# The experts' second matrices moved and multiplied in halves by contraction rows

### What does this kernel compute?

```python
def hier_moe(u, w_grp, b_grp, w_exp, b_exp, w1, w3, w2):
    ...
    gate = jax.nn.one_hot(g_sel[:, 0], N_GROUPS, dtype=jnp.float32)[:, :, None] * exp_w[:, None, :]
    out = jnp.zeros_like(t)
    for gi in range(N_GROUPS):
        hid = jax.nn.silu(jnp.einsum('td,edf->tef', t, w1[gi])) * jnp.einsum('td,edf->tef', t, w3[gi])
        hid = hid * gate[:, gi, :, None].astype(hid.dtype)
        out = out + jnp.einsum('tef,efd->td', hid, w2[gi])
    return out.reshape(b, s, d)
```

### What was edited?

The request for w2 of a quad is split in two: rows f = 0 of the four experts (512 KB each, 4 KB per partition where it was 8 KB), then rows f = 1. TensorE waits for the first rows with `w2_full` and for the second with `w2_rest`. The four `down_part` calls are taken rows by rows, and a new semaphore, `w2_free`, marks the end of the products with the first rows; the next quad's first rows are requested on it, the second rows on `w2_used` as before. In the last quad the order of the pieces and of the products stays, but its first rows are requested on `w2_free`.

```diff
+            def load_w2_rows(s, e, f):
+                load_part(w2_slots[e][:, 1024 * f:1024 * f + 1024], w2[4 * s + e, :, f:f + 1, :],
+                          S["w2_rest" if f else "w2_full"])
+
             def load_w2(s, e):
-                load_part(w2_slots[e], w2[4 * s + e, :, :, :], S["w2_full"])
+                for f in range(2):
+                    load_w2_rows(s, e, f)
...
                     for e in range(4):
                         load_w1(s + 1, e)
+                sp.wait_ge(S["w2_free"], done)
+                for e in range(4):
+                    load_w2_rows(s, e, 0)
                 sp.wait_ge(S["w2_used"], done)
                 if s + 1 < QUADS:
                     for e in range(4):
-                        load_w2(s, e)
+                        load_w2_rows(s, e, 1)
                     sp.wait_ge(S["w3_used"], done)
                     for e in range(4):
                         load_w3(s + 1, e)
-            for f, at, size, done in ((0, 0, 1024, "w2_full"), (1, 0, 512, "w2_rest"), (1, 512, 512, "w2_last")):
+            for half, done in ((0, "w2_rest"), (1, "w2_last")):
                 for e in range(4):
-                    load_part(w2_slots[e][:, 1024 * f + at:1024 * f + at + size],
-                              w2[4 * QUADS - 4 + e, :, f:f + 1, at:at + size], S[done])
+                    load_part(w2_slots[e][:, 1024 + 512 * half:1536 + 512 * half],
+                              w2[4 * QUADS - 4 + e, :, 1:2, 512 * half:512 * half + 512], S[done])
...
                     pe.wait_ge(S["w2_full"], 64 * s + 64)
                     pe.wait_ge(S["turned_done"], i + 2)
-                    if s + 1 < QUADS:
-                        pe.wait_ge(S["xe_done"], i * 2 + 3)
-                        for f in range(2):
-                            last = down_part(0, f)
-                        last.then_inc(S["y0_ready"], 1)
-                        pe.wait_ge(S["xe_done"], i * 2 + 4)
-                        for f in range(2):
-                            last = down_part(1, f)
-                        last.then_inc(S["w2_used"], 1)
-                    else:
-                        pe.wait_ge(S["xe_done"], i * 2 + 4)
-                        for half in range(2):
-                            down_part(half, 0)
-                        pe.wait_ge(S["w2_rest"], 64)
-                        down_part(0, 1).then_inc(S["y0_ready"], 1)
+                    pe.wait_ge(S["xe_done"], i * 2 + 3)
+                    down_part(0, 0)
+                    pe.wait_ge(S["xe_done"], i * 2 + 4)
+                    down_part(1, 0).then_inc(S["w2_free"], 1)
+                    pe.wait_ge(S["w2_rest"], 64 * s + 64)
+                    down_part(0, 1).then_inc(S["y0_ready"], 1)
+                    if s + 1 == QUADS:
                         pe.wait_ge(S["w2_last"], 64)
-                        down_part(1, 1).then_inc(S["w2_used"], 1)
+                    down_part(1, 1).then_inc(S["w2_used"], 1)
```

More of the change, by code:

```diff
@@ L314, in program @@
             r_stat r_rstd rows_ready r_row0 r_out res_ready m_ready sq2_done u_done cols_mm cols_done crow_mm crow_done lg_ready lg_max lg_exp lg_m2 lg_e2 mask_ready pos_ready trips_ready
-            sel_ready gsel_ready xe_ready xe_done w1_used res_in tables_done w3_used w2_used w2_full w2_rest w2_last gain_in silu_done hid_done turn_ready turned_done y0_ready y0_scaled y1_scaled y0_done y1_done y0_low y1_low
+            sel_ready gsel_ready xe_ready xe_done w1_used res_in tables_done w3_used w2_free w2_used w2_full w2_rest w2_last gain_in silu_done hid_done turn_ready turned_done y0_ready y0_scaled y1_scaled y0_done y1_done y0_low y1_low
             sums_ready squared root_ready places_set gained out_scaled
```

### Where does the old version spend its time?

The page is one execution under the profiler, slowest core; times in us unless marked ns, Lnnn a source line. Parts: engine busy times, 40 slices in busy tenths (PEclk is TensorE's granted clock), DMA queues, the critical chain, the costliest instruction groups (busy, mean ns, idle before and its releaser), DMA issues. The chain is left out here.

```text
span 1193.4 us, 18900 instructions
## 1 busy us (share of the span) xinstructions
PE 1112.0 (93%) x7747; PEld 922.7 (77%) x7747; DVE 711.0 (60%) x1073; ACT 502.5 (42%) x857; POOL 53.1 (4%) x94
## 2 busy tenths in 40 slices
PE   7898899999999999999999999999999999869567
PEld 5887699999879987999997878988887866536334
DVE  4487877787776667787787726746455742312113
ACT  4567534334355554434445524445544322212113
POOL 5000000100000000000100000000000000000000
PEclk9999999999999999999998999999999999979789
DMA  9943368877845433987863652455646699999996
GB/s 275 294 157 106 107 213 284 299 269 277 280 141 179 140 107 106 312 288 283 292 250 126 150 161 86 125 199 161 211 141 244 268 417 398 377 376 370 417 421 252
DMA packets 122480, 285.22 MB, mean 239 GB/s; under 512 B 11773, under 2 KB 72442, under 8 KB 110752
## 3 DMA queue, kind: packets, MB, share of 16 engines
q1 hardware_dynamic: 112480, 249.29, 58.6%
q0 software_dynamic: 9920, 34.80, 8.8%
HBM read 281.87 MB, written 2.20 MB: 238 GB/s over the span
## 5 line engine op out<-in xcount | busy, mean ns | idle before, releaser
L1963 DVE TENSOR_TENSOR w_lo<-ring,w_hi 128x1024 fp32r<-128x1024 f32 (+1 forms) x272 | 319.5, 1211 | 94.6 <-ACT w_hi L1481 85.2
L1481 ACT ACTIVATE w_hi<-ring 128x1024 fp32r<-128x1024 f32 (+1 forms) x272 | 277.7, 1050 | 155.3 <-PE acc L664 130.9
L662 PE MATMUL pp<-x_hi,w_hi 128*128 128x256 f32 x896 | 258.1, 288 | 5.4 <-DVE w_lo L1963 3.4
L664 PE MATMUL pp<-x_hi,w_lo 128*128 128x256 f32 x896 | 254.2, 284 | 0.0
L663 PE MATMUL pp<-x_lo,w_hi 128*128 128x256 f32 x896 | 254.1, 284 | 0.0
L662 PEld LDWEIGHTS pp<-x_hi,w_hi 128*128 128x128 f32 x896 | 172.2, 192 | 12.8 <-issue 7.8
L663 PEld LDWEIGHTS pp<-x_lo,w_hi 128*128 128x128 f32 x896 | 172.4, 192 | 1.4 <-issue 0.2
L664 PEld LDWEIGHTS pp<-x_hi,w_lo 128*128 128x128 f32 x896 | 172.3, 192 | 0.0
L662 PE MATMUL acc<-w_hi,x_hi 128*128 128x512 f32 (+2 forms) x320 | 127.6, 399 | 5.3 <-DVE x_lo L1948 4.1
L664 PE MATMUL acc<-w_hi,x_lo 128*128 128x512 f32 (+2 forms) x320 | 123.3, 385 | 0.0
L663 PE MATMUL acc<-w_lo,x_hi 128*128 128x512 f32 (+2 forms) x320 | 123.2, 385 | 0.0
(11 more groups left out here) (381 smaller groups left out, 1714.2 us busy)
## 6 DMA issues: line engine op xcount, KB each, us to landing
ring<-in_w_up_dram SPq DMA_DIRECT2D x32, 1024.0 KB, 5.5
ring<-in_w_down_dram SPq DMA_DIRECT2D x32, 1024.0 KB, 6.5
exp_ring<-in_w_dram SPq DMA_DIRECT2D x32, 1024.0 KB, 12.5
stage<-in_w_ada_dram POOLq DMA_DIRECT2D x48, 512.0 KB, 6.3
ring<-in_w_in_dram SPq DMA_DIRECT2D x24, 1024.0 KB, 5.4
big<-in_w_dram SPq DMA_DIRECT2D x15, 1024.0 KB, 17.6
ring<-in_w_in_a_dram SPq DMA_DIRECT2D x12, 1024.0 KB, 14.6
mod<-in_w_dram SPq DMA_DIRECT2D x11, 1024.0 KB, 15.8
```

The source lines that it names most:

```text
L662: pe.matmul(out, lhs[0], rhs[0], start=start, stop=False)
L664: return pe.matmul(out, lhs[1], rhs[0], start=False, stop=stop)
L1481: act.activation(shaped(high_half(b, k), raw), raw, ACT.Copy).then_inc(S["hi_ready"], 1)
L1963: dve.tensor_tensor(shaped(low_half(b, k), raw), raw, shaped(high_half(b, k), raw), ALU.subtract).then_inc(S["lo_ready"], 1)
```

### How fast was the old version?

| | us |
|---|---|
| median of 3 runs | 1195.76 |
| range of the 3 runs | 1194.09 to 1195.89 |
| profiled execution, its own time | 1195.16 |
| profiled execution, span | 1193.4 |
| TensorE matmul busy in the span | 1112.0 |
| VectorE busy in the span | 711.0 |
| ScalarE busy in the span | 502.5 |

### What happened to the run time?

New time over old: 0.9974, so close to no change.

The kernel became a little faster: 1193.68 us (median of 20 runs, 1191.06 to 1196.67) against 1196.32 us for the kernel before in the same comparison. The ratio is 0.9974, with a 95% interval of 0.9964 to 0.9984. The profiled execution took 1193.05 us, with a span of 1191.2 us and a mean granted TensorE clock of 0.976.

What follows compares the result with a forecast made beforehand. The prediction took the DMA queue to bound the experts' stage: 1195.8 us, less 7.9 of idle time regained, plus 10.2 for dearer w2 pieces, gives 1198.1 us. Predicted 1198 us, 8 times in 10 between 1188 and 1209.

Steps and rivals of the forecast that it cites:

- The queue bounds the stage, and only its idle time and the price of a byte count up to the last w3: Experts' stage: DMA queue, 424 GB/s when it has work, sets the end; less idle time saves, dearer bytes cost.
- The early request and the products taken rows by rows close gaps, each a different one: Two-chunk quads: first rows requested about 1.8 us earlier; half the products done before second rows land, about 3.3 us.
- The gaps give back 7.9 us: Three 6 us stretches losing 9.8 us: 2.8 us back in the first, 3.3 + 1.8 in the other two.
- Its 2.8 for the first gap: First low-rate stretch, 223 GB/s against 424: its 2.8 us loss counted as wholly regained.
- Six loads in pieces of 4 KB cost 1.7 us each, 10.2 us in all: w2 of quads 1 to 6: each 4.19 MB load takes 11.6 us at 362 GB/s, not 9.9 at 424.
- Behind the last w3 comes a tail of TensorE that the change leaves alone: After the last quad's w3 lands at 1169.8 us: TensorE's remaining work, unchanged, so no term in the sum.
- If the pieces ran at nearly 424 GB/s, only the gaps would count, with about 1189 us: Rival on w2 transfers: 362 GB/s comes from changing between transfers; no own chance, faster by over 0.2% had 0.36.

### Why was the prediction wrong?

The main cause of the measured gain of 2.6 us: the change fills idle time of the DMA queue, which brings all the experts' weights and bounds their stage. In three stretches of 6 us in which the queue ran dry, its idle time fell from 8.1 to 1.9 us. With the first rows of w2 requested late again, and all else as in the change, the idle stretches in front of the w2 requests reopened and the gain was gone: 1196.65 us. The change pays with dearer transfers and a slower tail (what TensorE does behind the last w3). The prediction was a little slower, 1198 us, as it priced the transfers too high; the kernel became a little faster, 1193.68 us.

- *The queue bounds the stage, and only its idle time and the price of a byte count up to the last w3.* This held. Against a steady 424 GB/s the queue lost 13.5 us before and 8.1 us after, and with 0.5 MB more moved in that window this is the 4.1 us by which the last w3 lands sooner.
- *The early request and the products taken rows by rows close gaps, each a different one.* This held by the traces. With the early request taken out (1196.65 us), the two gaps in front of a w2 request came back: DMA shares of 0.76 and 0.73 over 10 us, where the change has 0.96 and 0.97. With TensorE made to wait for both halves of w2 before its first product (1193.90 us), the gap in front of a w1 request came back: 0.57 over 6 us, against 0.45 before and 0.95 with the change over the same 6 us. By the time alone the rows-by-rows order is not shown to be worth anything, since 0.2 us lie within the noise. The traces show one reason: without it the last w3 came later, TensorE did not wait long in front of it, and the tail took 22.8 us instead of 25.4.
- *The gaps give back 7.9 us.* This came out nearly so, in part by luck. In the three stretches the idle time fell by 2.0, 2.8 and 1.4 us, 6.2 in all, where the prediction counted 2.8, 3.3 and 1.8. Its 2.8 for the first gap is the whole loss there, though the half down that it argues from is 1.8. Over the whole stage the idle time fell by about 8.0 us, an estimate from the sum over packets.
- *Six loads in pieces of 4 KB cost 1.7 us each, 10.2 us in all.* This step failed, and it turned the sum to the wrong side. It took one price, 362 GB/s, from a single 3 us stretch and applied it to every load. In that stretch the queue was short, with no request issued for 18 us before, and most of what it moved, counted in order, was not the w3 that the prediction took it for. Behind a full queue the pieces ran at 413 to 415 GB/s, 0.2 us more per load. They were dearer where the queue was short: 347 GB/s over 10 us with the pieces alone, where pieces of 8 KB ran at 394, and 330 GB/s in the first former gap with the whole change. In place of the 10.2 us stand some 3.3 us for the change, by the same estimate, and with these the prediction's sum would have given 1191.2 us. The pieces without anything else did cost 9.4 us (1205.53 us), but that is no support for the price. Its traced execution, the fastest of six, shows 5.3 us of later landing, of which 4.1 us are dearer transfers and 1.2 us new idle time, because a later w2 delays TensorE and the next requests. What made the other executions longer stays open, and so does why a short queue makes small pieces dear.
- *Behind the last w3 comes a tail of TensorE that the change leaves alone.* This step failed too: the sum has nothing for it. The tail grew from 23.6 to 25.4 us, and these 1.8 us bring the sum from 1191.2 to 1193.0. TensorE now reaches the last w3 4.7 us ahead of the data instead of 0.8, its granted clock falls, and the product behind the wait runs at 0.57 of full speed, in 6.36 us instead of 3.66. With five filler products in that wait the clock stayed at 1.00, the product took 3.66 us, and the kernel took 1189.89 us. TensorE: Matmul & The Clock Gate in the Trainium skill says, in Part 1, that the throttled state is the default and that activity releases it; the trace agrees, with 0.57 behind the idle wait and 1.00 behind the filler.
- *If the pieces ran at nearly 424 GB/s, only the gaps would count, with about 1189 us.* This rival was nearest to the truth, as the pieces behind a full queue came close to that rate. That the kernel with the filler took 1189.89 us is in part chance: its pieces were dearer as well, and its tail was 0.8 us shorter than in the kernel before.

### What carries over to other kernels?

In this case a transfer's price depended on the state of its queue. A price read off one short stretch should not be multiplied over loads that run behind a full queue, and before it is used one should see which transfer the stretch holds. A dearer transfer that TensorE waits for can open new gaps, and an earlier request can close them, so a cost and a gain that act through the same queue may not simply add. When a stage that is bound by transfers ends in a chain of TensorE, look at what TensorE does just before the last landing: an engine made to wait there can lose its clock and give part of the gain back, and a few filler products may keep it.

### What did the runs show of the hardware that was not expected?

- Requests for 64 partitions at a time, in turn for the lower and the upper half, ran at 221 GB/s with the DMA share at 1.02, where requests for 128 partitions ran at 422 GB/s in the same execution; the kernel took 1272.64 us. SBUF — State Buffer in the Trainium skill, under Door 1: The DMA port swizzle, says that partitions 0 to 63 reach only 8 of the 16 ports. The trace agrees in size: 221 of 422 is about half, and alternating the halves in one queue did not make up for it.
- A busy queue is not a fast one. In the changed kernel the stretch from 1016 to 1022 us has a share of 0.95 and a rate of 330 GB/s, and the one from 1092 to 1100 us a share of 1.03 and 429 GB/s. In the first of them a packet of 4 KB took 197 ns on average, against 163 from 1116 to 1125 us, behind a full queue. Whether the small pieces or the number of requests slows it after a gap was not settled.
- The longer TensorE waited for the last w3, the longer the same 64 instructions took behind the wait: 3.66 us after 0.8, 5.35 after 2.9 and 6.36 after 4.7 us, in three kernels; the granted clock over them was 1.00, 0.68 and 0.57. It is no rule for every wait: with the pieces alone two downs took 4.93 us behind a wait of 3.5 and 5.38 behind one of 2.3.
